# The down bias of 32 experts, moved from every expert's sum to one product of gate matrix and bias on the residual

## What was changed

The three bf16 parts of the down bias, their scratch in memory, their loads for each expert and their two matmuls for each expert are gone; the first product of a down sum now opens it. The gate of every token for every expert (`gtab`, 128 x 4 x 32) is reduced from `gate_at`, turned by TensorE and saved (`gturn`). The down bias is loaded four times below itself (`bd4`, 128 x 1024, four loads of 128 KB) behind the store of `hf`, whose place it takes. After tiles 0, 2, 4 and 5 of the second expert's gate and up products TensorE forms two products of 32 x 128 by 32 x 512 in float32, and VectorE adds their two banks to the residual `x2`. The copy of the residual to `acc_d` is issued by ScalarE only after this, before the sigmoid of the second expert; the first scatter, and no longer the start of the gathers, waits for it.

```diff
-        b_dn = sb("b_dn", [P, 512], BF16, 199)
+        bd4 = sb("bd4", [P, D], F32, 154)
+        gtab = sb("gtab", [P, NT, E], F32, 199)
+        gturn = sb("gturn", [P, P], F32, 199.5)
...
+        BIAS_TILE = (0, 2, 4, 5)
...                                                      SyncE
+                    sp_.wait_ge(hf_out, 16 * NT)
+                    sp_.wait_ge(hf_turned, NT)
+                    for t in range(NT):
+                        sp_.dma_start(bd4[t * E:(t + 1) * E, :], a["b_down"][0]).then_inc(bd_in, 16)
                     for n in range(SLOTS, GU):
                         load(0, n)
...
-                    if n == PER - 2:
-                        sp_.wait_ge(e_used, e * PER - (DN - 1))
-                        load_dn_bias(e - 1, bdn_in)
...                                                      ScalarE
-            for t in range(NT):
-                act.dma_start(acc_d[t * P:(t + 1) * P, :], x2[:, t, :]).then_inc(acc_in, 16)
-            act.dma_start(acc_d[SEQ:SEQ + BLK, :], x2[0:BLK, 0, :]).then_inc(acc_in, 16)
...
                     if n == PER - 2:
+                        if second:
+                            act.wait_ge(bias_added, NT)
+                            for t in range(NT):
+                                act.dma_start(acc_d[t * P:(t + 1) * P, :], x2[:, t, :]).then_inc(acc_in, 16)
+                            act.dma_start(acc_d[SEQ:SEQ + BLK, :], x2[0:BLK, 0, :]).then_inc(acc_in, 16)
                         sig(e)
...                                                      TensorE
+                pe.wait_ge(gtab_ready, 1)
+                pe.transpose(ps[:, 5, 0:P], gtab.rearrange("p t e -> p (t e)"), ident[:, :]).then_inc(gtab_turned, 1)
+
+            def bias_of_pair(r):
+
+                if r == 0:
+                    pe.wait_ge(gturn_ready, 1)
+                    pe.wait_ge(bd_in, 16 * NT)
+                else:
+                    pe.wait_ge(bias_added, r)
+                n = r % 2
+                for q in range(2):
+                    t = 2 * (r // 2) + q
+                    mm = pe.matmul(ps[:, 4 + q, :], gturn[t * E:(t + 1) * E, :], bd4[t * E:(t + 1) * E, 512 * n:512 * n + 512],
+                                   start=True, stop=True)
+                mm.then_inc(bias_done, 1)
...
-            def down_bias(rows_=P):
-
-                for n in range(2):
-                    pe.matmul(ps[0:rows_, 4 + n, :], onesb[32 * n:32 * n + 3, 0:rows_], b_dn[32 * n:32 * n + 3, :], start=True, stop=False)
...
                     if isinstance(e, int) and e == 1 and k == GU - DN - 1:
                         turn_a(0)
+                    if isinstance(e, int) and e == 1 and k in BIAS_TILE:
+                        bias_of_pair(BIAS_TILE.index(k))
...
-                pe.wait_ge(bdn_in, (e + 1) * 32)
                 if isinstance(e, int) and e == 0:
                     pe.wait_ge(pads, 4)
                     pe.wait_ge(gslot_ready, 1)
-                down_bias()
+                    pe.wait_ge(bias_added, NT)
...
-                                               w_[:, m % BUFS, FF * kk + 512 * n:FF * kk + 512 * n + 512], start=False,
+                                               w_[:, m % BUFS, FF * kk + 512 * n:FF * kk + 512 * n + 512],
+                                               start=(m == 0 and kk == 0 and z_ == 0),
...                                                      VectorE
+                dve.tensor_reduce(gtab[:, :, :], gate_at.rearrange("p (t k) e -> p t e k", k=TOPK), AX.X, ALU.add).then_inc(gtab_ready, 1)
...
+                dve.wait_ge(gtab_turned, 1)
+                dve.tensor_copy(gturn[:, :], ps[:, 5, 0:P]).then_inc(gturn_ready, 1)
+
+            def add_bias(r):
+                dve.wait_ge(bias_done, r + 1)
+                n = r % 2
+                two = x2[:, 2 * (r // 2):2 * (r // 2) + 2, 512 * n:512 * n + 512]
+                dve.tensor_tensor(two, two, ps[:, 4:6, :], ALU.add).then_inc(bias_added, 1)
...
+                    if second and n - AHEAD in BIAS_TILE:
+                        add_bias(BIAS_TILE.index(n - AHEAD))
...                                                      GpSimd
             gather(0, xg_in)
-            pool.wait_ge(acc_in, 16 * (NT + 1))
...
-                    if not (isinstance(e, int) and e == 2):
+                    if isinstance(e, int) and e == 2:
+                        pool.wait_ge(acc_in, 16 * (NT + 1))
+                    else:
                         pool.wait_ge(y_out, (e - 2) * 16)
```

More of the change, by code:

```diff
@@ L239, in build @@
         raw_gu = sb("raw_gu", [P, 512], F32, 80)
-        raw_dn = sb("raw_dn", [2 * E, 512], F32, 82)
         part_gu = sb("part_gu", [P, 3, 512], BF16, 84)
-        part_dn = sb("part_dn", [2 * E, 3, 512], BF16, 87)
         b_gu = sb("b_gu", [P, 512], BF16, 198)
-        b_dn = sb("b_dn", [P, 512], BF16, 199)
+        bd4 = sb("bd4", [P, D], F32, 154)
+        gtab = sb("gtab", [P, NT, E], F32, 199)
+        gturn = sb("gturn", [P, P], F32, 199.5)
         xg = sb("xg", [BLK, D], F32, 142)
@@ L307, in build @@
         bgu_d = nc.dram_tensor("b_gate_up_parts", (4, E, 3, 512), BF16).ap()
-        bdn_d = nc.dram_tensor("b_down_parts", (2, E, 3, 512), BF16).ap()
         acc_d = nc.dram_tensor("acc_scratch", (SEQ + BLK, D), F32).ap()
@@ L397, in build @@
         e_used = sem("e_used")
-        parts_out, pads, bgu_in, bdn_in = sem("parts_out"), sem("pads"), sem("bgu_in"), sem("bdn_in")
+        parts_out, pads, bgu_in = sem("parts_out"), sem("pads"), sem("bgu_in")
+        bd_in, gtab_ready, gtab_turned, gturn_ready, bias_done, bias_added = (
+            sem(x) for x in ("bd_in", "gtab_ready", "gtab_turned", "gturn_ready", "bias_done", "bias_added"))
         pool_part = sem("pool_part")
@@ L484, in load_gu_bias @@
                     sp_.dma_start(b_gu[32 * n:32 * n + 3, :], bgu_d[n, e]).then_inc(done, 16)
-            def load_dn_bias(e, done):
-                for n in range(2):
-                    sp_.dma_start(b_dn[32 * n:32 * n + 3, :], bdn_d[n, e]).then_inc(done, 16)
             def body(e):
@@ L494, in body @@
                         sp_.dma_start(ring[:, m, :].rearrange("p (k n) -> p k n", k=2), down_tile(E - 1, m)).then_inc(w_in[m], 16)
-                    sp_.wait_ge(e_used, (E - 1) * PER + GU - DN + 1)
-                    load_dn_bias(E - 1, bdn_in)
                     return
@@ L500, in body @@
                         load(0, n)
-                    sp_.wait_ge(parts_out, 32)
+                    sp_.wait_ge(parts_out, 16)
                     load_gu_bias(0, bgu_in)
+                    sp_.wait_ge(hf_out, 16 * NT)
+                    sp_.wait_ge(hf_turned, NT)
+                    for t in range(NT):
+                        sp_.dma_start(bd4[t * E:(t + 1) * E, :], a["b_down"][0]).then_inc(bd_in, 16)
                     for n in range(SLOTS, GU):
@@ L528, in experts_sync @@
                         load_gu_bias(e, more_w)
-                        load_dn_bias(e, more_w)
                 sp_.wait_ge(y_out, 16 * E * NBLK)
@@ L779, in routing_pe @@
                         mm.then_inc(more_turn, 1)
-                        pe.wait_ge(more_w, b * (PER + 6) * 16)
+                        pe.wait_ge(more_w, b * (PER + 4) * 16)
                         gate_up_bias(BLK)
@@ L790, in routing_pe @@
                         mm.then_inc(more_turn, 1)
-                        down_bias(BLK)
                         pe.wait_ge(more_af, b)
@@ L795, in routing_pe @@
                                 mm = pe.matmul(ps[0:BLK, 4 + n, :], af[:, k, 0:BLK], ring[:, k // 2, FF * (k % 2) + 512 * n:FF * (k % 2) + 512 * n + 512],
-                                               start=False, stop=(k == KD - 1))
+                                               start=(k == 0), stop=(k == KD - 1))
                         mm.then_inc(more_dn, 1)
@@ L1095, in _ @@
                         if x == ("v", 0):
-                            act.wait_ge(parts_out, 32)
+                            act.wait_ge(parts_out, 16)
                         dst = {"mv": vm, "v": v, "cc": cu}[g][:, c, :] if g in ("mv", "v", "cc") else gate[:, EARLY_GATES.index(g), c, :]
@@ L1510, in _ @@
                 pool.dma_start(raw_gu[n * E:(n + 1) * E, :], a["b_gate_up"][0][:, 512 * n:512 * n + 512]).then_inc(raw_in, 16)
-            for n in range(2):
-                pool.dma_start(raw_dn[n * E:(n + 1) * E, :], a["b_down"][0][:, 512 * n:512 * n + 512]).then_inc(raw_in, 16)
-            pool.wait_ge(raw_in, 16 * 6)
+            pool.wait_ge(raw_in, 16 * 4)
             after(pool.tensor_scalar(raw_gu[2 * E:4 * E, :], raw_gu[2 * E:4 * E, :], 1.0, None, ALU.add))
[L1515 to L1519, removed]
+            for q in range(3):
+                after(pool.tensor_copy(part_gu[:, q, :], raw_gu[:, :]))
+                if q < 2:
+                    after(pool.tensor_tensor(raw_gu[:, :], raw_gu[:, :], part_gu[:, q, :], ALU.subtract))
```

(1 more changed line is left out.)

## The computation

```python
def moe_ffn(h, w_router, b_router, w_gate_up, b_gate_up, w_down, b_down):
    logits = (h @ w_router + b_router)                  # (512 tokens, 32 experts)
    top_val, top_idx = lax.top_k(logits, 4)
    gate = jax.nn.softmax(top_val, axis=-1)
    ...
    def expert_block(args):
        xb, e = args
        gu = xb @ w_gate_up[e] + b_gate_up[e]           # (.., 2048)
        g, lin = jnp.split(gu, 2, axis=-1)
        g = jnp.minimum(g, 7.0)
        lin = jnp.clip(lin, -7.0, 7.0)
        act = g * jax.nn.sigmoid(1.702 * g) * (lin + 1.0)
        return act @ w_down[e] + b_down[e]              # (.., 1024)
    ...
    return jnp.einsum('tk,tkd->td', gate, y_assign)     # each token: its 4 experts, weighted

def reference(...):
    ...                                # three gated token mixers, then x = x + merged @ w_o
    hf = rms_norm(x, ffn_norm_g[l]).reshape(b * s, d)
    x = x + moe_ffn(hf, ...)
```

## The kernel as it stood

| what | value |
|---|---|
| time of the profiled execution | 1775.94 us |
| span of its trace | 1773.8 us |
| TensorE busy, share of the span | 1696.8 us, 96% |
| VectorE busy | 1320.6 us, 74% |
| ScalarE busy | 1073.8 us, 61% |
| matmuls of the down bias (L707) | 64, the first at 675.8 us, the last at 1742.1 us |
| data moved in the 40 slices, experts' stage | 359 to 393 GB/s |
| TensorE idle before it turns the first expert's tokens, until the gather has landed | 9.72 us, ending at 616.56 us |
| ScalarE waiting for a tile of the down weights to land, 700 to 1740 us | 11.9 us in 12 waits, the longest 1.6 us |
| one VectorE pass over two PSUM banks (L877, 96 x 1024) | 1.21 us |
| the five DMA issues of the residual's copy (L558, L559) | 600.2 to 603.1 us |

### Its profile

One profiled execution on the slowest core, in us unless ns is written; L12 is line 12 of the kernel. 1 busy time (PEld: TensorE's weight loads), 2 busy tenths in 40 slices (PEclk: granted clock), 3 DMA queues, 4 the chain that ended last, 5 costly groups with the idle time before them and its releaser, 6 DMA issues.

```text
span 1773.8 us, 22623 instructions
## 1 busy us (share of the span) xinstructions
PE 1696.8 (96%) x7846; PEld 1367.2 (77%) x7846; DVE 1320.6 (74%) x1022; ACT 1073.8 (61%) x965; POOL 204.2 (12%) x190
## 2 busy tenths in 40 slices
PE   6999999999999699999999999999999999999995
PEld 5767766667888578888888888888888888888884
DVE  5772533435344579989998999899899989998993
ACT  6543224433232357777777776877677777777772
POOL 3300000000000101111112111211121111111110
PEclk9999998999999589999999999999999999999997
DMA  7323121012232669999999999999999999999993
GB/s 258 109 71 119 48 71 48 24 48 89 101 138 79 228 258 334 381 386 359 389 383 372 370 379 392 359 384 386 383 369 375 388 379 370 383 381 380 369 382 106
DMA packets 104872, 480.35 MB, mean 271 GB/s; under 512 B 10320, under 2 KB 10912, under 8 KB 72032
## 3 DMA queue, kind: packets, MB, share of 16 engines
q1 hardware_dynamic: 94864, 450.46, 66.6%
q0 software_dynamic: 8704, 24.75, 6.2%
q10 hardware_dynamic: 1264, 4.59, 0.7%
HBM read 466.58 MB, written 19.86 MB: 274 GB/s over the span
## 4 chain that ended last, share of the span: by engine, by line
PE 90%; DVE 4%; ACT 3%; issue 1%; DMA 0%; POOL 0%; POOLq 0%; ACTq 0%; DVEq 0%
PE ps L719 40%; PE ps L1231 20%; PE ps L740 20%; PE ps L1290 1%; PE ps L689 1%; PE ps L696 1%; PE ps L1302 1%; PE ps L1313 1%; PE ps L648 1%; PE ps L707 1%; PE ps L702 1%; PE ps L1242 1%; DVE wl L1369 1%; DMA xg<-hf_scratch,now 0%; PE ps L1261 0%
## 5 line engine op out<-in xcount | busy, mean ns | idle before, releaser
L802 DVE TENSOR_TENSOR el<-ring,eh 128x2048 fp32r<-128x2048 f32 x384 | 860.2, 2283 | 100.6 <-ACT eh L547 100.6
L547 ACT ACTIVATE eh<-ring 128x2048 fp32r<-128x2048 f32 x384 | 728.4, 1916 | 158.4 <-PE ps L719 109.1
L719 PE MATMUL ps<-eh,xh 128*128 128x512 f32 x1024 | 279.5, 395 | 3.0 <-DVE xl L862 3.0
L719 PE MATMUL ps<-el,xh 128*128 128x512 f32 x1024 | 275.4, 391 | 0.0
L719 PE MATMUL ps<-eh,xl 128*128 128x512 f32 x1024 | 274.5, 390 | 0.0
L719 PEld LDWEIGHTS ps<-eh,xh 128*128 128x128 f32 x1024 | 190.7, 189 | 48.8 <-DVE el L802 5.7
L719 PEld LDWEIGHTS ps<-el,xh 128*128 128x128 f32 x1024 | 193.4, 189 | 40.5
L719 PEld LDWEIGHTS ps<-eh,xl 128*128 128x128 f32 x1024 | 193.0, 189 | 40.3
L740 PE MATMUL ps<-eh,ah 128*128 128x512 f32 x512 | 161.9, 398 | 0.0
L1369 DVE TENSOR_TENSOR wl<-ring,wh 128x2048 fp32r<-128x2048 f32 x40 | 92.9, 2323 | 92.0 <-ACT wh L1080 92.0
L1231 PE MATMUL ps<-hh,wh 128*128 128x512 f32 x384 | 159.3, 415 | 0.0
(11 more groups left out here) (261 smaller groups left out, 1826.0 us busy)
## 6 DMA issues: line engine op xcount, KB each, us to landing
ring<-in_w_gate_up_dram SPq DMA_DIRECT2D x256, 1024.0 KB, 9.0
ring<-in_w_down_dram SPq DMA_DIRECT2D x128, 1024.0 KB, 8.6
ring<-in_w_in_dram SPq DMA_DIRECT2D x26, 1024.0 KB, 5.1
ring<-in_w_mem_kv_dram SPq DMA_DIRECT2D x4, 1024.0 KB, 6.9
ring<-in_w_o_dram SPq DMA_DIRECT2D x4, 1024.0 KB, 4.9
xm<-in_x_dram SPq DMA_DIRECT2D x4, 512.0 KB, 10.5
ring<-in_w_br_sb_dram SPq DMA_DIRECT2D x2, 1024.0 KB, 5.0
ring<-in_w_br_conv_dram SPq DMA_DIRECT2D x2, 1024.0 KB, 5.1
```

Source lines behind the costliest of these rows:

```text
L547: act.activation(eh[:, n % BUFS, :], ring[:, slot_of(e, n), :], ACT.Copy).then_inc(w_hi, 1)
L719: mm = pe.matmul(ps[:, n, :], x_[:, k, :], w_[:, k % BUFS, 512 * n:512 * n + 512], start=False, stop=(k == GU - 1 and z_ == 2))
L802: dve.tensor_tensor(el[:, n % BUFS, :], ring[:, slot_of(e, n), :], eh[:, n % BUFS, :].bitcast(F32), ALU.subtract).then_inc(w_lo, 1)
```

## A guess before measuring

TensorE was taken to bound the experts' stage, with memory close behind. The sum was 1774.6 - 10.2 (bias pairs) + 4.7 (new products, gate turn) + 1 (stalls) - 1 (start) = 1769.1 us; predicted 1769 us, range 1763.5 to 1774.

## On the chip

Change in run time: -0.47%.

The changed kernel takes 1767.0 us (median of six runs, 1760.59 to 1768.0) against 1774.03 us for the kernel before, measured beside it (median of six, 1771.94 to 1777.52). The ratio is 0.9953, with a 95% interval of 0.9938 to 0.9968: faster by about 8 us, 5.7 to 11 us. The prediction was 1769 us, in a range of 1763.5 to 1774.

A forecast was written before the change was run, and what follows sets the result against it.

The forecast's parts named there:

- TensorE bounds the stage: Experts' stage, 1200 to 1300 us: TensorE is busy for all 100 us at full granted clock, VectorE for 90.9 us.
- What a pair gives back: Two bias matmuls removed per expert, ahead of its first down product: 0.32 us back each, 10.2 us for 32 experts.
- What the new products cost: Second expert: eight float32 matmuls of 512 columns, 0.56 us of TensorE each, add about 4.5 us.
- The 0.2 us for the turn of the gate matrix: Turning the gate matrix was to add 0.2 us, beside the eight products' 4.5 us.
- Stalls, 1 us forecast: 1 us of stalls for VectorE's four additions and the residual's copy, now in the stage with full DMA queues.
- The start, 1 us back: At the start the residual's copy no longer competes with the first gather (TensorE idle 9.72 us): 1 us back.
- The memory as a bound: Experts' stage: memory stands close behind TensorE, DMA share 1.01 and 377 GB/s, though the page's slices reach 393 GB/s.
- The strongest way to a slower kernel: If transfers cannot go faster, the 10.2 us are not gained and added costs stay: about 1781 us.
- the largest term: The removed bias pairs of the 32 experts, put at 10.2 us of gain.
- the 5.7 us put down for it: Added costs in the sum: 4.7 us for the products and gate matrix's turn, 1 us for stalls.

## Review

### Why the prediction was right in its sum, and where its terms missed

**The main cause.** The kernel became faster because TensorE, which is busy without a gap through the experts' stage, no longer runs a pair of small bias matmuls for each of 32 experts. An expert takes 34.59 us instead of 35.07 us. With such a pair put back alone, without its loads, the interval was 35.07 us again and the kernel took 1779.76 us, 14.5 us over the changed one by the ratios. Against this stand the eight float32 products that now form all down biases at once: without them and VectorE's additions (the down bias is then missing from the result) the second expert's gate and up products took 31.23 us instead of 36.75 us, and the kernel 1757.14 us. In the two traces the 30 intervals from the third expert on give back 14.1 us, the second expert takes 5.6 us more and a wait behind it 0.7 us; the start, 1 us earlier, and the first expert, 1 us longer at the low clock, cancel. That makes the 7.9 us between the spans.

**TensorE bounds the stage.** Right: between 1200 and 1300 us it is busy for 100 of 100 us before and after, and what was put on it or taken from it showed in the interval of an expert each time. It waits once, 2.1 us for ScalarE ahead of the last expert's down products, before and after alike.

**What a pair gives back: 0.32 us forecast, 0.47 us measured.** This is the first term that was mis-sized, 10.2 us where 32 times 0.472 us are 15.1 us. The 0.32 us was read as the time from the start of the pair to the start of the next product. But the pair also starts late: the transposes ahead of it are followed after 0.75 us by a small matmul and after 0.60 us by a full product. One small matmul costs as much as two (35.06 and 35.07 us), one with 64 rows as much as one with three (35.05 us), while one with 96 or 128 rows costs 0.17 or 0.20 us (34.76 and 34.79 us). So some 0.2 us of the 0.47 us is the pass of 512 columns, and 0.27 us is going from full operands to ones of at most 64 rows and back. In the Trainium skill, the page "TensorEngine Tiling (Array Packing)" lists among the key properties of its section on tiling modes that "Mode switching requires drain". The step between 64 and 96 rows agrees with that rule; the price is the trace's.

**What the new products cost: 4.5 us forecast, 5.1 us measured.** The size is close by luck, as two errors nearly cancel. The forecast divided 9.0 us by 16 and took 0.56 us for one product of 64 rows by 512 columns. But the 16 are instructions, and there are two for each float32 product. In the kernel before, one such product looks like this, from its start to the start of the matmul behind it 1.05 us:

```profile
261.92 1.12 PE L1290 MATMUL ps<-qT,kT 64*128 64x512 f32 x2 [0.77 <-DVE osb L1458]
262.97 0.23 PE L1292 MATMUL ps<-maskb,identb 128*128 128x128 bf16 x1
```

Eight of them one after the other would be some 8.4 us by this row. The forecast did not count on the second thing either: two bias products that use different rows of the array run side by side, in 1.06 us for both, which makes 4.2 us for the eight. Each pair is entered from full products and left again, which adds 0.08 us ahead and 0.13 us behind: 1.27 us, four times. The whole interval grew by 5.6 us; the rest lies around the first pair, where the clock rose later (the third group of that expert's products, at the low clock for longer, was followed after 1.84 us where it had been 1.39 us before). In five other kernels with the same eight products the interval was 4.6 to 5.2 us over the 31.23 us without them. The 0.2 us for the turn of the gate matrix did not show: TensorE waits there for VectorE anyhow.

**Stalls, 1 us forecast.** About right for this execution: VectorE's four additions, 1.21 to 1.22 us each, cost TensorE no wait. The copy of the residual, issued among the weights, held up the first scatter and the gather behind it, and TensorE stood for 0.58 us. In other kernels with the same copy and the same products TensorE stood for 0 to 0.6 us there.

**The start, 1 us back.** The size is near, the reason missed. The forecast had the gather land sooner, because the copy of the residual no longer competes with it. The wait for the gather was 9.72 us before and 9.52 us after, and 9.39 to 9.86 us in the six other kernels without that copy ahead of it: by the two traces 0.2 us, less than the executions differ by among themselves, so nothing shows that the copy had held the gather up. From the first matmul on positions (595.00 us before, 594.58 us after) to the first turn of tokens 21.56 us passed before and 20.95 us after, 0.6 us less. The larger part of this is a wait of TensorE of 0.36 us for VectorE's mask (ending at 601.63 us before) that is gone, in the changed kernel and in the six others. Before, one VectorE instruction ahead of that mask (at 599.32 us) took 0.77 us, and its twin in the changed kernel (at 598.90 us) 0.37 us; why was not tried.

**The memory as a bound.** The strongest way to a slower kernel was that transfers cannot go faster. They could: 381 GB/s between 1200 and 1300 us where it was 377, and no wait of TensorE for a tile. A DMA share of 1.01 did not mean that nothing was left. (The highest slice of the page before shows 392 GB/s, and not the 393 that the forecast names.)

**Right sum, by how much luck.** The forecast gain was 5.5 us, and the largest term alone was 4.9 us too small. The time still came out within the range, because the range was 10.5 us wide, because the new work with its wait and the clock took about 1.6 us more than the 5.7 us put down for it, and because the last two pairs showed little: TensorE finished 0.77 us sooner behind the last turn, and the end of the kernel took 0.7 us longer.

### What to carry to other kernels

On an engine that never idles, measure a removable instruction from the pace of the loop with and without its kind, and not from its own start to its neighbour's: what comes before it can be delayed by it too. A small matmul of few rows in a stream of full ones is paid for its columns and once more for the change of operand height on both sides, so gather such matmuls in one place, or give them operands of 96 rows or more where that is free. Before a row's time is divided by its count, count the products in the kernel: here each float32 product was two instructions, and its price was read at half. Work that is the same for all iterations, as a gate times a bias, can be done once when it fits into a lead of the other engines.

### What the runs showed of the hardware that had not been expected

The price of a single bf16 matmul of 512 columns and 128 output columns, between float32 transposes and full products, as the added interval of an expert: 0.46 us with 64 rows, 0.47 us with 3 rows, 0.17 us with 96 rows, 0.20 us with 128 rows.

A float32 product of 512 columns is two instructions and takes 1.05 to 1.06 us at the full clock. Two such products on different rows of the array (32 rows each) start within 0.01 us of each other and take 1.06 us together.

The clock in the mixer stage differs from execution to execution, by nearly as much as the change is worth. Busy time, clock and DMA of two stretches, first before, then after:

```profile
380.00:420.00 40.00, 34.82 (x153) 26.19 (x153) 18.65 (x20) 22.23 (x24) 0.00 (x0) 1.00 0.17 54
560.00:616.00 56.00, 41.31 (x217) 37.18 (x215) 26.95 (x67) 19.48 (x36) 4.35 (x6) 0.71 0.47 167
```

```profile
380.00:420.00 40.00, 36.00 (x138) 26.46 (x138) 16.45 (x19) 22.44 (x24) 0.00 (x0) 0.87 0.13 40
560.00:616.00 56.00, 41.31 (x236) 36.63 (x235) 28.85 (x68) 21.34 (x38) 4.35 (x6) 0.78 0.40 141
```

The changed kernel came to the turn of the normalised rows 3.6 us later than the kernel before (578.18 against 574.58 us), and had made that up by the routing: 48 instructions of its router products ran from 587.67 us for 7.10 us, those of the kernel before from 584.90 us for 10.29 us, at the low clock. This is not the change: with the pair put back, a kernel that shares the changed mixer stage came to the same turn at 574.30 us. Of the 3.6 us, 2.4 us arose between about 250 and 400 us, where no instruction was altered. What makes the clock fall earlier or later there was not tried. The scatter of single executions, 1760.59 to 1768.0 us for the changed kernel, is of this size; so is the difference of 6.5 us at the first expert's start between the kernels with one matmul of 96 and of 128 rows. The interval of an expert, in contrast, repeats to 0.01 us within a trace once the first few are past. Differences under half a per cent are therefore better read from the steady part of the trace than from single times.
